# Fewer projections ahead of attention, the others among its first ten steps, and x's first tile ahead of the weights

### What is the reference?

```python
h = rmsnorm(x, g[0])                       # (B, 2048, 1024)
proj = h @ w_in                            # 2304 columns
q, k, v, gate_b, gate_c, conv_in = split(proj)      # 512, 128, 128, 512, 512, 512
q = apply_axial_rope(rmsnorm(q per head), tables)   # 8 heads of 64
k = apply_axial_rope(rmsnorm(k per head), tables)   # 2 heads of 64
attn = softmax(q k^T / 8) v
conv = gate_b * dwconv3(gate_c * conv_in)
x = x + rmsnorm(concat(attn, conv) @ w_out)
x = x + rmsnorm(conv_ffn(rmsnorm(x)))
```

### Which lines change?

The list of items ahead of attention is cut from 22 to 6 in layer 0 and from 18 to 7 in layer 2. Ten (layer 0) and six (layer 2) items are placed between the steps 0 to 10; in these steps no other fills run. The q items of tile 1 and the other z items go to the ordinary fills. The rate of fills goes from 2.7 for a step to 2.8 up to step 200 and 2.2 from there. Products wait for each chunk of the normalised tile instead of the last. The first weights are fetched when x's fourth chunk has landed, the next three when all eight have; later tiles of x are issued one after the other. Odd chunks of the squares of x's tiles 1 to 3 move from ScalarE to GpSimd. In the lead phase the cosine product and the shuffle read the PSUM bank directly, with no copy to SBUF. The norm of the last region of layer 1 writes its root to SBUF, and its places move behind the lead. The core of the diff:

```diff
-ATT = {0: 100.0, 2: 1300.0}
+ATT = {0: 100.0, 2: 1192.0}
...
 LEAD_ITEMS = {
-    0: [("pre", 0), ("k", 0), ("q", 0, 0), ("q", 0, 1), ("pre", 1), ("q", 0, 2), ("q", 0, 3), ("v", 0), ("pre", 2),
-        ("v", 1), ("k", 1), ("q", 1, 0), ("q", 1, 1), ("pre", 3), ("q", 1, 2), ("q", 1, 3), ("z", 0, 0), ("z", 0, 1),
-        ("v", 2), ("k", 2), ("v", 3), ("k", 3)],
-    2: [("v", 0), ("v", 1), ("z", 0, 0), ("z", 0, 1), ("k", 0), ("q", 0, 0), ("q", 0, 1), ("q", 0, 2), ("q", 0, 3),
-        ("k", 1), ("q", 1, 0), ("q", 1, 1), ("q", 1, 2), ("q", 1, 3), ("v", 2), ("k", 2), ("v", 3), ("k", 3)],
+    0: [("pre", 0), ("k", 0), ("q", 0, 0), ("v", 0), ("q", 0, 1), ("pre", 1)],
+    2: [("v", 0), ("k", 0), ("q", 0, 0), ("q", 0, 1), ("v", 1), ("q", 0, 2), ("q", 0, 3)],
 }
+FRONT_ITEMS = {
+    0: [("q", 0, 2), ("q", 0, 3), ("k", 1), ("v", 1), ("pre", 2), ("k", 2), ("v", 2), ("pre", 3), ("k", 3), ("v", 3)],
+    2: [("k", 1), ("z", 0, 0), ("k", 2), ("v", 2), ("k", 3), ("v", 3)],
+}
+FRONT = {0: {0: 4, 2: 5, 4: 7, 6: 8, 8: 10}, 2: {0: 2, 4: 4, 8: 6}}
-RATE = 2.7
+RATE = (2.8, 2.2)
...
-def fill_items():
-    out = [("z", 0, 2), ("z", 0, 3)] + [("gb", 0, t) for t in range(4)]
+def fill_items(li):
+    out = list(FRONT_ITEMS[li])
+    out += [("z", 0, t) for t in range(4) if ("z", 0, t) not in out]
+    out += [("q", 1, j) for j in range(4)]
+    out += [("gb", 0, t) for t in range(4)]
...
     def proj(self, b, w, o, a, n=512):
         for kc in range(NCH):
+            if a // 512 < 4 and self.h0_of is not None:
+                self.h_ready(self.h0_of, a // 512, kc)
...
-            self.pe.wait_ge(self.vec_done, ("h0", 0, tt, 7))
+            self.pe.wait_ge(self.vec_done, ("h0", 0, tt, kc))
...
-            credit += 2 * RATE
+            if i < 10:
+
+                values(i)
+                while self.n_items < FRONT[li].get(i, 0):
+                    next(f)
+                continue
+            credit += 2 * RATE[i >= 200]
...
+            if li == 0 and i in (1, 5):
+                self.act_sq0(2 if i == 1 else 3)
...
+        if self.now < ATT[li] - 1:
+            dve.wait_ge(self.act_done, ("rsq",) + full)
+            dve.wait_ge(self.cos_landed, ("cos", li, self.table_of(key)))
+            self.vdid(dve.stt(a[:, :], bk, self.col(f"g{key[0]}{li // 2}"), self.ct[:, :], ALU.mult, ALU.mult), ("ra0",) + full)
+            self.vdid(dve.shuffle(b[:, :], bk), ("rb",) + full, *self.freed(full))
+            return
         dve.wait_ge(self.mm_done, full)
         self.vdid(dve.copy(a[:, :], bk), ("qc",) + full, *self.freed(full))
...
-        for k in range(NSLOT):
+        pool.wait_ge(self.x_landed[3], ("x0", 0, 3))
+        self.fetch(0)
+        pool.wait_ge(self.x_landed[7], ("x0", 0, 7))
+        for k in range(1, NSLOT):
             self.fetch(k)
...
+    def pool_sq0(self, tt):
+        pool = self.po
+        for c in range(1, NCH, 2):
+            x = self.x(c, tt * 512, tt * 512 + 512)
+            pool.wait_ge(self.x_landed[7 + tt], ("x0", tt, 0))
+            self.pdid(pool.tt(self.h(c, tt * 512, tt * 512 + 512), x, x, ALU.mult), ("sq0", tt, c))
...
         for tt in range(1, 4):
             c = self.x_landed[7 + tt]
+            if tt > 1:
+                sp.wait_ge(self.x_landed[6 + tt], ("x0", tt - 1, 0))
```

More of the change, by code:

```diff
@@ L370, in __init__ @@
         self.ring_order = {0: {}, 2: {}}
+        self.root_list = {0: [], 2: []}
         self.bank_by = before["bank_by"] if before else {}
@@ L530, in tensor @@
         self.pe = pe
+        self.h0_of = None
         self.side = Beside()
@@ L729, in pe_norm_chain @@
         for d in range(NCH):
-            yield from self.side.until(base + (11.3 + 0.5 * d if r < 2 else 3.5 + 0.1 * d))
+            yield from self.side.until(base + (11.3 + 0.5 * d if r < 2 else 6.5))
             if d == 0:
@@ L744, in proj, with h_ready @@
         self.last = ins
-    def h_ready(self, li, tt):
+    def h_ready(self, li, tt, kc):
         if li == 0:
-            self.pe.wait_ge(self.vec_done, ("h0", 0, tt, 7))
+            self.pe.wait_ge(self.vec_done, ("h0", 0, tt, kc))
         else:
-            self.pe.wait_ge(self.vec_done, ("h0", 2, (0, 1, 2, 2)[tt], 7))
+            self.pe.wait_ge(self.vec_done, ("h0", 2, (0, 1, 2, 2)[tt], kc))
     def pe_item(self, li, it, nextbank):
@@ L758, in pe_item @@
             tt = it[1]
-            b = 6 + tt % 2
+            b = 6 + tt if tt < 2 else nextbank()
             self.take([b], ("pre", tt))
             for c in range(NCH):
-                pe.wait_ge(self.act_done, ("sq0", tt, c))
+                pe.wait_ge(self.sq0_by(tt, c), ("sq0", tt, c))
                 ins = pe.mm(self.bank(b), self.ones[:, :], self.h(c, tt * 512, tt * 512 + 512), c == 0, c == 7)
@@ L766, in pe_item @@
             self.ev_note(("pre", tt))
+            if tt > 1:
+                self.root_list[0].append((0, "pre", tt))
             return
@@ L769, in pe_item @@
             tt = it[1]
-            self.h_ready(li, tt)
+            self.h0_of = li
             if kind == "k":
@@ L798, in pe_item @@
                 for kc in range(NCH):
+                    self.h_ready(li, tt, kc)
                     a = tt * 512 + tk * 128
@@ L875, in pe_item, with sq0_by @@
             yield
+    def sq0_by(self, tt, c):
+        return self.pool_done if tt and c % 2 else self.act_done
     def pe_stat(self, li, nextbank):
@@ L888, in pe_stat @@
         ins.then_inc(self.mm_done.h, self.mm_done.mark(key, ("rsqused", li, i)))
+        self.root_list[li].append(key)
         self.ev_note(key[1:])
@@ L907, in pe_lead @@
             self.now = LEAD[li] + i
-            if li == 2 and it == ("v", 2):
-                self.side.drain()
             m = 0
@@ L935, in fill @@
         def fill():
-            for it in fill_items():
+            for it in fill_items(li):
                 if it[0] == "o" and it[2] == 0:
@@ L942, in fill @@
                     m += 1
-                    self.real = True
                     yield
-                    if m == 5 and self.owing is not None and self.owing != it:
+                    if m == (28 if it[0] == "v" else 7) and self.owing is not None and self.owing != it:
                         self.pe_stat(li, otherbank)
+                self.n_items += 1
         f = fill()
-        self.real = False
+        self.n_items = 0
         steps = [(qt, j, kc) for qt in range(4) for j in range(4) for kc in range(16)]
@@ L1285, in act_norm_chain @@
         for d in range(NCH):
-            yield from self.side.until(base + (3.8 + d if r < 2 else 0.8 + 0.35 * d))
+            yield from self.side.until(base + (3.8 + d if r < 2 else 2.35 + 0.5 * d))
             act.wait_ge(self.x_by(1, r, d), ("x", 1, r, d))
@@ L1289, in act_norm_chain @@
             ins.then_inc(self.act_done.h, self.act_done.mark(("sq2", 2, r, d)))
-        yield from self.side.until(base + (15.3 if r < 2 else 4.3))
+        yield from self.side.until(base + (15.3 if r < 2 else 6.85))
         act.wait_ge(self.mm_done, ("s2", 2, r, 7))
         s = self.span([6, 7], b - a)
-        self.act_root(s, s, (("r2", 2, r), []), 1.0 / D)
+        if r < 2:
+            self.act_root(s, s, (("r2", 2, r), []), 1.0 / D)
+        else:
+            self.act_root(s, self.hf[0][:, 0:b - a], (("r2", 2, r), self.freed(("S2", 2, r))), 1.0 / D)
     def act_last_chain(self, r, base):
@@ L1306, in act_event @@
             act.wait_ge(self.mm_done, key)
-            self.act_root(bk, bk, (("rp", tt), []), 1.0 / D)
+            if tt < 2:
+                self.act_root(bk, bk, (("rr",) + full, []), 1.0 / D)
+            else:
+                self.act_small_root(li, full, bk, 1.0 / D)
         elif kind in ("k", "q"):
-            act.wait_ge(self.vec_done, ("qc",) + full)
+            if self.now < ATT[li] - 1:
+                src = self.bank(self.banks(full)[0])
+                act.wait_ge(self.mm_done, full)
+            else:
+                src = self.at[self.ring(full)][:, :]
+                act.wait_ge(self.vec_done, ("qc",) + full)
             i = self.nrsq
@@ L1313, in act_event @@
                 act.wait_ge(self.mm_done, ("rsqused", li, i - 2))
-            ins = act.act(self.rsq[i % 2][:, :], self.at[self.ring(full)][:, :], AF.Square)
+            ins = act.act(self.rsq[i % 2][:, :], src, AF.Square)
             ins.then_inc(self.act_done.h, self.act_done.mark(("rsq",) + full))
@@ L1318, in act_event @@
             act.wait_ge(self.mm_done, full)
[L1319 to L1327, removed]
+            self.act_small_root(li, full, bk, 1.0 / 64)
         elif kind == "v":
@@ L1352, in act_event, with small_root, root_read, act_small_root @@
             ins.then_inc(self.act_done.h, self.act_done.mark(("ro",) + full))
+    def small_root(self, full):
+        return self.at[6 + self.root_list[full[0]].index(full) % 2][:, :]
+    def root_read(self, full):
+        p = self.root_list[full[0]][self.root_list[full[0]].index(full) - 2]
+        if p[1] == "pre":
```

(77 more changed lines are left out.)

### What did one profiled run look like?

One profiled execution on the slowest core, in us unless ns is written; L12 is line 12 of the kernel. 1 busy time (PEld: TensorE's weight loads), 2 busy tenths in 40 slices (PEclk: granted clock), 3 DMA queues, 4 the chain that ended last, 5 costly groups with the idle time before them and its releaser, 6 DMA issues.

```text
span 3110.9 us, 43956 instructions; the slowest of 8 cores (3104.6 to 3110.9 us)
## 1 busy us (share of the span) xinstructions
PE 2848.5 (92%) x18431; PEld 1608.7 (52%) x18520; DVE 1995.0 (64%) x2439; ACT 1704.5 (55%) x2219; POOL 1318.9 (42%) x1168
## 2 busy tenths in 40 slices
PE   4799988999998998999968999889999999899996
PEld 1233323666565665666633333246665666566664
DVE  4565565747789585846565565557485868958282
ACT  3576775536454554545436776745355645454342
POOL 2312155725456363525242114456273645635251
PEclk8899999999999999999999999999999999999998
DMA  6211212666656564666612112236665665557684
GB/s 155 41 31 31 42 34 38 112 111 102 107 95 105 88 110 86 104 115 102 117 38 48 32 31 48 41 55 115 104 113 90 107 105 95 102 104 145 108 145 90
DMA packets 73302, 267.60 MB, mean 86 GB/s; under 512 B 7824, under 2 KB 7952, under 8 KB 73104
## 3 DMA queue, kind: packets, MB, share of 16 engines
q0 software_dynamic: 61632, 241.20, 46.5%
q1 hardware_dynamic: 11472, 23.58, 2.5%
HBM read 497.53 MB, written 8.39 MB: 163 GB/s over the span
## 4 chain that ended last, share of the span: by engine, by line
PE 65%; DVE 18%; ACT 9%; POOL 4%; issue 2%; DMA 1%; SPq 0%; DVEq 0%; ACTq 0%; POOLq 0%
PE ps L247 65%; DVE tmp L261 8%; DVE hT L261 4%; ACT pt L253 3%; POOL xT L257 2%; DVE at L261 1%; ACT tmp L252 1%; POOL hT L257 1%; ACT L253 1%; DVE at L273 1%; DVE ev L261 1%; DMA xT<-xT 1%; ACT hT L252 1%; ACT ps L253 1%; POOL sq L257 0%
## 5 line engine op out<-in xcount | busy, mean ns | idle before, releaser
L247 PE MATMUL ps<-hT,w 128*128 128x342 bf16 (+6 forms) x9484 | 1544.1, 320 | 68.1 <-DVE tmp L261 35.7
L247 PEld LDWEIGHTS ps<-hT,w 128*128 128x128 bf16 x9536 | 921.1, 98 | 665.5 <-issue 78.6
L261 DVE SCALAR_TENSOR_TENSOR tmp<-ps,prm,tmp 128x682 f32<-128x682 f32 (+4 forms) x1056 | 969.2, 926 | 374.8 <-ACT tmp L252 355.1
L252 ACT ACTIVATE tmp<-ps,prm 128x682 f32<-128x682 f32 (+4 forms) x528 | 436.2, 829 | 641.9 <-PE ps L247 640.1
L247 PE MATMUL ps<-act,w 128*128 128x342 bf16 (+5 forms) x4224 | 646.7, 309 | 12.2 <-DVE act L261 10.6
L253 ACT ACTIVATE pt<-ps,cst 128x1024 bf16<-128x1024 f32 x512 | 537.8, 1115 | 168.5 <-PE ps L247 168.5
L247 PEld LDWEIGHTS ps<-act,w 128*128 128x128 bf16 x4224 | 412.3, 98 | 218.4 <-DVE act L261 13.4
L257 POOL TENSOR_TENSOR act<-tmp,tmp 128x682 bf16<-128x682 f32 (+4 forms) x252 | 413.5, 1641 | 176.5 <-ACT tmp L252 175.2
L293 POOL DMA_DIRECT2D w<-w_up x264 | 152.5, 578 | 398.2 <-PE ps L247 356.7
L252 ACT ACTIVATE sqa<-ps 128x340 bf16<-128x340 f32 (+3 forms) x192 | 87.3, 455 | 362.2 <-PE ps L247 362.2
L252 ACT ACTIVATE tmp<-tmp 128x682 f32<-128x682 f32 (+4 forms) x264 | 201.9, 765 | 19.6 <-DVE tmp L261 19.3
(11 more groups left out here) (111 smaller groups left out, 2339.2 us busy)
## 6 DMA issues: line engine op xcount, KB each, us to landing
w<-w_up POOLq DMA_DIRECT2D x264, 512.0 KB, 5.7
w<-w_dn POOLq DMA_DIRECT2D x96, 704.0 KB, 7.1
w<-w_out POOLq DMA_DIRECT2D x32, 512.0 KB, 5.2
w<-w_in POOLq DMA_DIRECT2D x22, 512.0 KB, 5.5
xT<-xT SPq DMA_DIRECT2D x3, 2048.0 KB, 27.6
cos<-cosT SPq DMA_DIRECT2D x12, 256.0 KB, 2.9
wp<-w_pool POOLq DMA_DIRECT2D x6, 512.0 KB, 6.3
yT<-xT SPq DMA_DIRECT2D x8, 343.5 KB, 3.5
```

Source lines behind the costliest of these rows:

```text
L247: return self.ride(self.e.matmul(out, lhsT, rhs, start=start, stop=stop), last)
L252: return self.ride(self.e.activation(out=out, in_=in_, func=func, scale=scale), last)
L261: return self.ride(self.e.scalar_tensor_tensor(out=out, in0=in0, scalar=scalar, in1=in1, op0=op0, op1=op1), last)
```

### How long did it take before?

| | before |
|---|---|
| device time, median of 3 | 3110.61 us |
| profiled execution, its own time | 3112.52 us |
| its span (slowest core) | 3110.9 us |
| spans of the 8 cores | 3104.6 to 3110.9 us |
| granted TensorE clock, mean of each core | 0.976 to 0.978 |
| TensorE (PE) busy | 2848.5 us, 92% |
| VectorE (DVE) busy | 1995.0 us, 64% |
| ScalarE (ACT) busy | 1704.5 us, 55% |
| GpSimd (POOL) busy | 1318.9 us, 42% |
| chain that ended last | PE 65%, DVE 18%, ACT 9%, POOL 4% |

### What did the forecast say?

TensorE was taken to carry the kernel elsewhere, VectorE's rotations to set the pace in the projection phases of layers 0 and 2. 44 - 21 + 8 = 31 us and 27 - 17 + 16 = 26 us, together 57, gave 3055 us, range 3030 to 3088.

### Did it help?

The edit cost 1.2% of the run time.

The kernel became slower: 3148.88 us in the profiled execution beside a median of 3110.30 us (4 runs) of the kernel before, ratio 1.0125 with a 95% interval of 1.010 to 1.0149, so +38.6 us where 55 us less were forecast.

What follows compares the result with a forecast made beforehand.

Steps and rivals of the forecast that it cites:

- x's first tile ahead of the weights, about 10 us: Front of layer 0: the wait for x, whose transfers weights and later x share, is removed, about 10 us.
- Step 12 at 97 us instead of 141, and at 1640 instead of 1667: Start of attention, layers 0 and 2: step 12 comes earlier, for gains of 44 and 27 us.
- the chain that the scores wait for: Steps 0 to 12: scores wait for k tiles through norm, product, rotation, three times, some 18 us a tile.
- 96 and 80 products moved, 0.22 us of TensorE's time each, that is 21 and 17 us: Behind step 12, layers 0 and 2: moved products of 512 columns give back 21 and 17 us.
- An even pace of products recovers 8 and 16 us of idle in the late attention: Late attention, layers 0 and 2: TensorE has room, 87.58 of 100 us busy; even pace recovers about 8 and 16 us.
- ScalarE stays below the step, with 1.05 us per exponential: Attention steps: ScalarE's 1.05 us per exponential stays below the step of about 1.5 us.
- The feed-forward parts untouched: The feed-forward stretches behind attention are not touched by the change.
- The strongest way to the other side: First ten steps: forced products, k waits, low clock; moved products stretch later steps; both layers lose about 5 us, 3121 us; slower 0.06.

### Why was the prediction wrong?

**The main cause.** The kernel became 38.6 us slower (3148.88 beside 3110.30 us), where 55 us less were forecast. The change moved 98 products of 512 columns in layer 0 and 82 in layer 2 to behind attention step 12, where TensorE had nothing to spare. Before, about 32 of them in each layer had run in the first steps of attention, and the others ahead of it, beside VectorE's rotations. Behind step 12 they cost 41.3 and 43.5 us, about 0.47 us each, and took back all of the 49.6 us that the part up to step 12 gained. At the same time TensorE was idle for 31 and 18 us in the steps 0 to 12. With 80 of these products put back into those gaps the kernel took 3114.4 us instead of 3143.6, beside 3107.7 before (medians over the four cores of one die); that is 29.2 of the 35.9 us. What the other 100 cost, the four q items of each layer among them, is read from the traces and not from a run that moves them.

**x's first tile ahead of the weights, about 10 us: right.** On the kernel before, this part alone made step 12 come 12.3 us earlier and the kernel 10.4 us faster (ratio 0.9969).

**Step 12 at 97 us instead of 141, and at 1640 instead of 1667: right way, too much.** These 44 and 27 us were 29.7 and 19.9. The two starting points were read some 3 us too early (143.7 and 1669.9 us, mean of 8 cores), and the chain that the scores wait for was sized too small. It was put at 18 us for a k tile; in the kernel after, kT tiles of layer 0 come at 72.1, 92.3 and 112.8 us on core 0, 20 us apart, and the first of these already 41 us behind the k tile ahead of them (30.8 us). In that time the norm, the rotations of four items and their turns on VectorE, ScalarE and GpSimd all stand in front of it. The parts of one such chain, VectorE's timeline of core 0:

```profile
79.87 6.19 DVE L267 SCALAR_TENSOR_TENSOR hT<-xT,prm,at 128x512 bf16<-128x512 f32 x8 [6.32 <-ACT at L258]
87.53 0.69 DVE L279 COPY at<-ps 128x512 f32<-128x512 f32 x1 [1.46 <-PE ps L253]
...
89.10 1.79 DVE L267 SCALAR_TENSOR_TENSOR at<-at,prm,cos 128x512 f32<-128x512 f32 x1
92.34 0.69 DVE L267 SCALAR_TENSOR_TENSOR kT<-at,at 128x512 bf16<-128x512 f32 x1 [1.45 <-POOL at L263]
```

VectorE itself waits in it, 6.32 us for ScalarE's root, 1.46 for TensorE and 1.45 for GpSimd: in layer 0 this part had turned from a list that VectorE bounds into one serial chain. The gain up to step 12 that failed to come is 21 us of the miss.

**96 and 80 products moved, 0.22 us of TensorE's time each, that is 21 and 17 us: right as count and as bare price.** The trace has 98 and 82, at 0.216 us 21.2 and 17.7 us. It was not all that they cost, as the next step shows.

**An even pace of products recovers 8 and 16 us of idle in the late attention: the step that failed.** The two sizes were worked out from no row. TensorE's idle rose by 11.0 and 17.3 us instead, and 20 us more at 1.2 GHz cost up to 10 us in each layer. With the 14 us that the steps behind step 12 were to lose and the 84.8 that they lost, this is 71 us of the miss. A late window of 100 us (350 to 450 us), with TensorE busy for 87.58, was read as room for products. It was not room for these. Before the change, steps 12 to 52 took 1.4 us each with 0.2 us of idle in all (39.20 of 40 us busy from 140 to 180 us), and the idle lay mainly at the q items (3.6 us for a group of four) and behind step 160, where the output products wait for attention itself. Even there it was not filled: behind step 176 of layer 0 there are now 45 more products, the stretch takes 117.0 us instead of 103.6, and the idle is 15.8 us instead of 14.9; in layer 2 it is 21.7 instead of 15.0. Three changes of pace and order left the idle at 38 to 47 us a layer and the time near 3143.6 us: with the small product for a q item's sum of squares placed earlier it was 3139.6 us, with no additional products behind q and k items and a higher rate 3143.1, with q and gb items in turn 3145.5.

**ScalarE stays below the step, with 1.05 us per exponential: right in the mean, wrong at the q items.** ScalarE's busy time is 54% after and 55% before. But each q item behind step 12 puts a root in two parts (0.69 and 0.63 us) and a square (0.61 us) between exponentials, and most of TensorE's waiting there is for exponentials: 23.0 us on core 0 in layer 0, 18.4 before.

**The feed-forward parts untouched: right,** +0.7 us for all that lies outside steps 12 to 255 of the two attention layers and what leads up to step 12 in each.

**The strongest way to the other side** (forced products and waits for k in the first ten steps, a low clock there, moved products that stretch the later steps) named the right mechanism, but gave it a net loss of 5 us a layer and 6 in 100. The net loss was 11.6 us in layer 0 and 23.6 in layer 2. In the first 12 steps the clock was low for 33.5 and 17.2 us (4.7 and 5.0 before).

What stays open: why idle rose by 17.3 us in layer 2 and by 11.0 in layer 0, with the same four q items more. At these four lie 7 us at steps 36 to 44 of layer 0 and 10 us at steps 28 to 44 of layer 2. The later q groups also wait longer than before, part of the idle between steps 128 and 176 has gone, and no run separates these.

### What carries over to other kernels?

Work that is moved from a front that waits into a loop that is full is paid in full, and waits can come with it, as its chains over the other engines run there too: here 0.47 us for a product of 0.216. Count the idle of the steps that it really moves into, not that of another window. A serial chain in front is the place for independent products: first fill its gaps, then shorten it. An early start of a loop is worth little if its next steps wait for the same chain.

### What did the runs show of the hardware that was not expected?

The granted clock fell although the single waits of TensorE before it were short: at 165.8 us of the kernel after (core 0) it is at 1.2 GHz, after waits of 0.49, 0.56, 1.04, 0.56, 0.56 and 1.47 us between 151 and 166 us, with products between them. Before the change the clock stood at 2.4 GHz through the q items at steps 64 to 80, with 3.6 us of idle in 35.0.

In the kernel after (core 0), the cosine product on VectorE, from SBUF, took 1.79 us when GpSimd's sine product of 1.27 us began at the same time (89.08 us), and 0.75 us when GpSimd did nothing beside it (106.90 us). No run here tests why.
